# Recurrent stage: narrow score blocks, grouped sample products, modulations placed between weight tiles

## What was changed

- **Scores.** A chunk's 128 x 128 scores are divided into 32-wide parts (CW = 32, CG = 4). Levels of half-width 16 and less and the diagonal lie within the four diagonal blocks of 32: for each of these six, four matmuls of 32 x 32 over 128 rows, one in each column group. The levels of 32 and 64 are rectangles that need no mask: two matmuls of 32 x 32 and one of 64 x 64 into another bank, which ScalarE copies to `Am` in three pieces (`far`). VectorE masks 192 columns and sums them in four instructions, one for each 32 partitions. `Am` is zeroed once.
- **Order.** `levels(t+2)` stands behind `output(t)`; levels 0 and 1 stand ahead of the loop. Value units: (4, 5) ahead of the loop, the others in chunks 1, 3, 5 and 6. The next query tile is split at chunk 6.
- **Samples.** `sst` has a tile of its own and is loaded at the head's start. Its product has it as moving operand (256 columns) and spread queries `ecs` (32 columns for each sequence, 4 of them not zero) as stationary, in four column groups; the result is copied by ScalarE (`osb`) and summed over the groups by a matmul with `fold`. For the updates SP replicates the 32 rows of keys and of values to all four row groups by six DMAs; a selection `pick` makes two masked copies, and the 8 matmuls run in four row groups.
- **Modulations.** Units 9, 13, 17, 21: behind the decay gates, between and behind the two z tiles, behind the values of chunk 4. POOL asks for the first two weight sets between the z and v tiles.
- **DVE** waits for the previous head's store of the gated result ahead of the level differences, not at the head's end.

```diff
-        V_UNITS = {(0, 2): 17, (2, 4): 18, (4, 5): 19, (5, 6): 20, (6, 7): 22, (7, 8): 24, (8, 9): 25}
-        M_UNITS = [15, 16, 21, 23]
+        G_UNIT, Z_UNITS = 6, [10, 11, 12, 14, 15, 16]
+        V_UNITS = {(0, 2): 18, (2, 4): 19, (4, 5): 20, (5, 6): 22, (6, 7): 23, (7, 8): 26, (8, 9): 27}
+        V_CHUNK = {1: (5, 6), 3: (6, 7), 5: (7, 8), 6: (8, 9)}
+        M_UNITS = [9, 13, 17, 21]
 SP, head
-                    sp.wait_ge(s_lv, CH * (i + 1))
                     sp.dma_start(sst[:], A["state_gla"]...)
+                    sp.wait_ge(s_kT, 3 * i + 3)
+                    for j in range(1, CG):
+                        sp.dma_start(khT[CW * j:CW * (j + 1), NT, :], khT[0:TS, NT, :]).then_inc(s_krep, 16)
+                    sp.wait_ge(s_v, 7 * i + 7)
+                    for j in range(1, CG):
+                        sp.dma_start(v[CW * j:CW * (j + 1), NT, :], v[0:TS, NT, :]).then_inc(s_vrep, 16)
                     sp.wait_ge(s_st, 8 * i + 8)
 PE, levels
-                        for r, (a, b) in enumerate(todo):
-                            mm = nc.tensor.matmul(psL[0:n, ...], a, b, start=True, stop=True)
+                            for r in range(ND):
+                                key, query = (X[:, r + 2, :],) * 2 if r + 2 < NL else (kT, qT)
+                                for j in range(CG):
+                                    a = lo + CW * j
+                                    nc.tensor.matmul(psL[CW * j:CW * (j + 1), b, r * CW:(r + 1) * CW], key[:, a:a + CW], query[:, a:a + CW], start=True, stop=True)
+                            for j in (0, 2):
+                                nc.tensor.matmul(psL[CW * j:CW * (j + 1), f, ...], X[:, 1, a:a + CW], X[:, 1, a + CW:a + 2 * CW], ...)
+                            mm = nc.tensor.matmul(psL[0:2 * CW, f, CW:3 * CW], X[:, 0, lo:lo + 2 * CW], X[:, 0, lo + 2 * CW:lo + 4 * CW], ...)
 PE, head
-                    modulate(0)
-                    modulate(1)
+                    modulate(0)
+                    for m in range(2):
+                        weights(i, Z_TILE + m)
+                        for j in range(3):
+                            project(i, Z_UNITS[3 * m + j], Z_TILE + m, j)
+                        modulate(1 + m)
                     weights(i, V_TILE + 1)
                     project_v(0, 2)
                     project_v(2, 4)
+                    project_v(4, 5)
+                    modulate(3)
...
+                    for r in range(2):
+                        for j in range(CG):
+                            b = CG * r + j
+                            mm = nc.tensor.matmul(psO[CW * j:CW * (j + 1), 0:DV], ecs[:, CW * b:CW * (b + 1)], sst[:, b, :], start=(r == 0), stop=(r == 1))
+                    mm.then_inc(s_so, 1)
+                    pe.wait_ge(s_vrep, 48 * (i + 1))
+                    pe.wait_ge(s_khm, i + 1)
+                    for r in range(2):
+                        for j in range(CG):
+                            rows = slice(CW * j, CW * (j + 1))
+                            mm = nc.tensor.matmul(psL[:, j, r * DV:(r + 1) * DV], khm[rows, r, :], v[rows, NT, :], start=True, stop=True)
 ACT
+                    def far(t):
+                        A_(Am[0:CW, a, CW:P], psL[0:CW, f, 0:3 * CW], ACT.Copy)
+                        A_(Am[CW:2 * CW, a, 2 * CW:P], psL[CW:2 * CW, f, CW:3 * CW], ACT.Copy)
+                        A_(Am[2 * CW:3 * CW, a, 3 * CW:P], psL[2 * CW:3 * CW, f, 2 * CW:3 * CW], ACT.Copy).then_inc(s_off, 1)
 DVE, chunk
-                        V.tensor_reduce(Am[:, t % 2, :], tmp[:].rearrange("p l t -> p t l"), AX.X, ALU.add).then_inc(s_A, 1)
+                        for j in range(CG):
+                            rows = slice(CW * j, CW * (j + 1))
+                            last = V.tensor_reduce(Am[rows, t % 2, rows], md[rows].rearrange("p (l t) -> p t l", l=ND), AX.X, ALU.add)
```

More of the change, by code:

```diff
@@ L410, in gla @@
     MODS, MS, MW = 4, 2, 384
+    ND = NL - 1
     with ExitStack() as c:
@@ L550, in head @@
                             pool.dma_start(wm[:, kk, D:D + 512], parts[2][rows, parts[3]:parts[3] + 512]).then_inc(s_wm[kk], 16)
-                        if n == 1 and not last:
-                            load(i + 1, Q_TILE)
-                            load(i + 1, K_TILE)
-                            load_g2(i + 1)
+                    load(i, Z_TILE)
+                    load(i, Z_TILE + 1)
+                    load_mods(0)
+                    load(i, V_TILE)
+                    load(i, V_TILE + 1)
+                    load_mods(1)
+                    load_mods(2)
+                    if not last:
+                        load(i + 1, Q_TILE)
+                    load_mods(3)
+                    if not last:
+                        load(i + 1, K_TILE)
+                        load_g2(i + 1)
                 load_g2(0)
@@ L812, in head @@
                     copy_v(2, 4)
+                    copy_v(4, 5)
+                    far(0)
                     copy_keys(0)
-                    copy_v(4, 5)
+                    far(1)
                     copy_keys(1)
@@ L823, in head @@
                         A_(Gs[:, :, t * P:t * P + n], psO[:, 0:2 * n].rearrange("p (a t) -> p a t", a=2), ACT.Copy).then_inc(s_oev, 1)
-                        if t == 5 and not last:
+                        if t + 2 < NT:
+                            far(t + 2)
+                        if t == 6 and not last:
                             high(i + 1, Q_TILE, V_UNITS[(8, 9)] - UNITS)
@@ L944, in head @@
                             dve.wait_ge(s_o, CH * i + t - 1)
-                        V.tensor_reduce(Am[:, t % 2, :], tmp[:].rearrange("p l t -> p t l"), AX.X, ALU.add).then_inc(s_A, 1)
+                        for j in range(CG):
+                            rows = slice(CW * j, CW * (j + 1))
+                            last = V.tensor_reduce(Am[rows, t % 2, rows], md[rows].rearrange("p (l t) -> p t l", l=ND), AX.X, ALU.add)
+                        last.then_inc(s_A, 1)
                         dve.wait_ge(s_up, NT * i + t + 1)
@@ L952, in head @@
                             V.scalar_tensor_tensor(state[:, t % 2, :], state[:, (t - 1) % 2, :], dec[:, t:t + 1], psK[:, 0:DV], ALU.mult, ALU.add).then_inc(s_st, 1)
-                        if t in (1, 2):
-                            keep_mods(t + 1)
+                        if t == 3:
+                            dve.wait_ge(s_krep, 48 * (i + 1))
+                            dve.wait_ge(s_fold, CG)
+                            for r in range(2):
+                                last = V.tensor_scalar(khm[:, r, :], khT[:, NT, :], pick[:, r:r + 1], None, ALU.mult)
+                            last.then_inc(s_khm, 1)
                         if t == 4:
                             place_mods()
-                        if t == 5 and not final:
+                        if t == 6 and not final:
                             low_part(i + 1, Q_TILE)
```

174 lines of the change are left out of this document (96 added, 78 removed).

## The computation

```python
q, k, v, z, glow = jnp.split(h @ w_in, [...], axis=-1)      # h: normed, modulated input
logg = log_sigmoid(glow @ w_g2 + b_g) / 16
# per chunk of tokens, cum = cumsum(logg)
o_inter = einsum('bthk,bhkv->bthv', qc * exp(cum), s)
attn    = einsum('bthk,bshk,btshk->bhts', qc, kc, exp(where(causal, cum_t - cum_s, -inf)))
o_intra = einsum('bhts,bshv->bthv', attn, vc)
s_new   = exp(last) * s + einsum('bshk,bshv->bhkv', kc * exp(last - cum), vc)
out = (rms_norm(o) * silu(z)) @ w_out
```

## The kernel as it stood

| | us |
|---|---|
| median of 3 runs (1923.95 to 1933.78) | 1925.84 |
| profiled execution | 1923.99 |
| its span | 1922.4 |
| recurrent stage in it, from the end of the low-rank gate product to the last sum of squares | 104 to 723 |

### One profiled run, no edit

One profiled execution on the slowest core, in us unless ns is written; L12 is line 12 of the kernel. 1 busy time (PEld: TensorE's weight loads), 2 busy tenths in 40 slices (PEclk: granted clock), 3 DMA queues, 4 the chain that ended last, 5 costly groups with the idle time before them and its releaser, 6 DMA issues. The chain is left out here.

```text
span 1922.4 us, 30766 instructions
## 1 busy us (share of the span) xinstructions
PE 1627.1 (85%) x9707; PEld 1312.5 (68%) x9707; DVE 719.4 (37%) x1314; ACT 693.6 (36%) x1209; POOL 234.2 (12%) x406
## 2 busy tenths in 40 slices
PE   5298798888979885959799898998979889798698
PEld 3087687877868765956567565666756667566598
DVE  4526526534635644341331414123151321414421
ACT  2433134125114213144434444443453434444411
POOL 0011001001001100002103112030211303111000
PEclk7699978978979977989899899998999989899799
DMA  7222224123222214232312223222231312223243
GB/s 308 98 77 88 69 68 132 34 86 111 71 68 79 99 47 145 89 132 82 93 35 77 75 60 90 60 62 64 62 89 59 92 35 75 75 63 95 86 123 90
DMA packets 126779, 165.53 MB, mean 86 GB/s; under 512 B 13939, under 2 KB 99346, under 8 KB 125691
## 3 DMA queue, kind: packets, MB, share of 16 engines
q0 software_dynamic: 25136, 79.34, 13.3%
q1 hardware_dynamic: 90634, 72.30, 12.1%
q10 hardware_dynamic: 10944, 12.98, 1.9%
HBM read 131.19 MB, written 33.37 MB: 86 GB/s over the span
## 5 line engine op out<-in xcount | busy, mean ns | idle before, releaser
L1394 PE MATMUL at_psP<-B,w 128*128 128x352 f32 x768 | 236.8, 464 | 16.1 <-ACTq L1562 16.1
L1394 PEld LDWEIGHTS at_psP<-B,w 128*128 128x128 f32 x768 | 145.2, 191 | 96.3 <-issue 20.0
L1371 POOL DMA_DIRECT2D at_vc<-in_cache_v x256 | 138.2, 540 | 283.1 <-issue 283.1
L1097 PE MATMUL op_ps<-op_G_high,op_w_high 128*128 128x352 f32 x384 | 128.2, 334 | 35.9 <-DVE op_G_low L1167 31.1
L567 PE MATMUL gl_psP<-Hh,gl_w_high 128*128 128x352 f32 x384 | 131.6, 343 | 3.1 <-issue 1.5
L1403 PE MATMUL at_psP<-w,B 128*128 128x128 f32 (+1 forms) x1152 | 132.4, 275 | 0.0
L1403 PEld LDWEIGHTS at_psP<-w,B 128*128 128x128 f32 (+1 forms) x1152 | 129.6, 183 | 2.7
L567 PE MATMUL gl_psP<-Hl,gl_w_high 128*128 128x352 f32 x384 | 128.8, 335 | 0.0
L567 PE MATMUL gl_psP<-Hh,gl_w_low 128*128 128x352 f32 x384 | 128.5, 335 | 0.0
L1097 PE MATMUL op_ps<-op_G_low,op_w_high 128*128 128x352 f32 x384 | 126.2, 329 | 0.0
L1097 PE MATMUL op_ps<-op_G_high,op_w_low 128*128 128x352 f32 x384 | 126.0, 328 | 0.0
(11 more groups left out here) (273 smaller groups left out, 3038.7 us busy)
## 6 DMA issues: line engine op xcount, KB each, us to landing
at_kc<-in_cache_k SPq DMA_DIRECT2D x256, 64.0 KB, 1.9
at_vc<-in_cache_v POOLq DMA_DIRECT2D x256, 64.0 KB, 2.2
w<-in_w_in_a POOLq DMA_DIRECT2D x24, 512.0 KB, 5.3
gl_wm<-in_ada_w_b POOLq DMA_DIRECT2D x16, 512.0 KB, 4.9
scr_xT<-B ACTq DMA_DIRECT2D x1, 4224.0 KB, 26.6
B<-scr_xT SPq DMA_DIRECT2D x8, 528.0 KB, 3.8
scr_x1T<-B SPq DMA_DIRECT2D x8, 528.0 KB, 5.1
B<-scr_x1T SPq DMA_DIRECT2D x8, 528.0 KB, 3.8
```

The lines of the kernel that those rows point to most:

```text
L1097: mm = nc.tensor.matmul(ps[:, u % 2, 0:THIRD], ws[:, b, k, :], thirds(gs[:, k, :])[j], start=(k == 0 and n == 0), stop=(k == KC - 1 and n ...
L1371: pool.dma_start(vc[:, bass.ds(n, 1), :], A["cache_v"][bass.ds(page, 1), :, bass.ds(i, 1), :].rearrange("n p h d -> p (n h) d")).then_inc( ...
L1394: mm = nc.tensor.matmul(psP[:, unit % 2, 0:THIRD], w[name][:, k, :], thirds(src[:, k, :])[unit % 3], start=(k == 0), stop=(k == KC - 1))
```

## On the chip

New time over old: 0.9312, so faster.

The kernel after the change takes 1794.47 us (median of four executions), beside 1924.89 for the kernel before, run with it: a ratio of 0.9312, 95% interval 0.9277 to 0.9347. One of the four executions took 1923.62 us at a granted clock of 0.81, where the others had 0.93; the ratio and its interval leave it out. The forecast was 1822, range 1785 to 1860. The direction and the mechanism were right; the saving was 130 us where 103 had been worked out. The profiled execution took 1793.7 us around a span of 1792.2, so its own saving is 1924.0 - 1793.7 = 130.3.

What follows compares the result with a forecast made beforehand. TensorE's own order (work, gaps, low-clock stretches) was taken to bound the four-head recurrent stage. Savings of 24.3 us a head, 97 for four, plus 5.4 for projections made 103: 1924 to 1821, given as 1822, range 1785 to 1860.

Steps and rivals of the forecast that it cites:

- sample section: Between a head's last chunk output and the next head's first projection: 5.9 us instead of 19.6, 13.7 saved a head.
- first projection behind it (three heads): First projection after the sample section: 5.0 us instead of 6.8, 1.8 saved in each of three heads.
- modulations, values' weights: Modulations spread between weight tiles so their waits are covered, less 1.8 us waiting for values' weights: 8.4 saved a head.
- gaps in the chunk loop: TensorE's idle time in the chunk loop: 4.8 us go, 5.2 come, so -0.4 a head.
- scores: Score block of each chunk: 1.45 us instead of 1.78, at 27 ns a record; 2.6 saved a head.
- the section under 7 us: Sign that the forecast is right: the sample section of a head takes under 7 us.
- the two gaps: Signs: about 4 us idle before chunk 7's output, about 1.8 us before the values' projections.
- the lower end: Score block's low estimate: four column groups at once, 12 ns a record, 0.65 us a chunk.
- The upper end: Score block's high estimate: 32-column records one after another on one group, 37 ns apart, 2.0 us a chunk.
- the rival that one of them doesn't overlap: Sample section: row or column groups don't overlap, or replicas land late; 1866 us, half of it 1844; chance 0.09.
- the other way of that rival: Opposite of the low clock spreading (chance 0.09): sample section wholly at the high level, 3 us a head back.
- the narrow scores load the array too little: Chunk loop, low-clock rival: thin scores help the low clock spread; 14 or 28 us, 1836 to 1850; chance 0.09.

Runs made afterwards that it cites:

- groups_in_turn: Changed kernel, but all near score products of one column group are issued before the next group's: 1819.7 us, +25.2 us.
- scores_undone: Changed kernel with the 16 full-width score records a chunk, one product and single sum over 1024 elements put back: 1817.3 us, +22.8 us.
- scores_twice: Changed kernel with every narrow 32-column score product issued a second time: 1809.7 us, +15.2 us.
- state_stationary: Changed kernel with the state again as stationary operand with 4 moving columns, updates still in row groups: 1816.4 us, +21.9 us.

## Looking back

### Why the prediction was right, and 27 us too high

Per head, by the prediction's steps, in us saved. First the second head, from its first sum-of-squares product to the next head's (156.6 us before, 123.8 after), then the mean of the four heads, which differ by where the low level fell:

| step | forecast | second head | where from | mean of four |
|---|---|---|---|---|
| sample section | 13.7 | 14.8 | 19.6 to 4.80 | 13.5 |
| first projection behind it (three heads) | 1.8 | 2.9 | 6.8 to 3.90 | 1.1 |
| modulations, values' weights | 8.4 | 6.6 | see below | 7.6 |
| gaps in the chunk loop | -0.4 | +0.6 | see below | +0.8 |
| scores | 2.6 | 7.4 | 8 x (1.78 - 0.86) | 7.4 |
| sum | 26.1 | 32.3 | head: 32.8 | 30.1; stage: 30.4 |

So the 27 us by which the forecast was too high are the scores (4.8 a head, 19 us) and 8.7 us behind the stage; what the other steps missed, up and down, cancels. Of its signs, the section under 7 us (at most 6.7) and the two gaps held; the score block (0.86 us for 1.2 to 1.7) and the heads (123.8 to 125.6 us, the last 114.5, for 127 to 130) came out below.

The sample section in the first, third and fourth head, and the way from the values' weights to the chunk loop in the second and third:

```profile
217.82:224.51 6.69, 6.13 (x40) 3.81 (x40) 2.11 (x6) 0.77 (x2) 0.00 (x0) 0.50 0.03 8
466.98:473.68 6.70, 6.14 (x41) 3.81 (x41) 2.12 (x6) 0.77 (x2) 0.00 (x0) 0.50 0.04 11
587.15:591.20 4.05, 3.49 (x40) 2.32 (x40) 1.28 (x5) 0.77 (x2) 0.00 (x0) 1.00 0.14 43
288.68:305.95 17.27, 17.27 (x136) 16.37 (x140) 14.50 (x30) 8.82 (x11) 2.02 (x4) 0.90 0.38 120
412.05:427.82 15.77, 15.77 (x136) 14.87 (x140) 14.50 (x30) 8.71 (x11) 2.02 (x4) 1.00 0.37 132
```

- **Scores: the term that was mis-sized.** The forecast took 27 ns a record and 1.45 us a block. Measured: the 52 near records start within some 0.6 us, 12 ns each, which was the lower end, "four groups at once scale with the columns"; the block is 0.86 us. That is 0.59 x 32 = 19 us of the 27. The upper end came from four records that one wouldn't call a run, and "the layout changes twice or three times" was a guess where the rows offered none; they show the change to the 64-wide far product and out of it in the 0.25 us from 319.67 to 319.93 (L659). The Trainium skill ("TensorE: Matmul & The Clock Gate", Back-to-back issue gap) puts the floor at about 25 ns from start to start. These runs agree with it inside one column group (23 ns) and not across four (12, and 9 for the added ones): the measurement decides.
- **Groups: right, and a little dearer than charged.** Wholly at the low level (first and third head) 16 state records take 1.93 us and 16 updates 2.09, 121 and 131 ns each, against the 112 that I took for both; at the high level (fourth head) 1.07 and 1.15, 67 and 72 ns, against 56. The section is 6.69, 4.80, 6.70 and 4.05 us in the four heads, 5.6 on average; 5.9 was forecast. Undone one at a time these products cost 21.9 and 20.6 us, 10 and 13.5 of it through the clock; the rival that one of them doesn't overlap is ruled out. The Trainium skill ("TensorE: Matmul & The Clock Gate", Part 3: Packing small matmuls) says that a weight load overlaps running products only when the row group differs. The state products, the scores and the modulations share all rows and differ in column group, and they overlap, loads included (the window 319.07:319.93 holds 55 records of products and 55 of loads); groups_in_turn, which takes just that difference away between neighbours, costs 25 us.
- **Modulations: right, the second head excepted.** All 28.3 us of waiting went, and the new wait is 1.84 us (forecast 1.8). I booked 1.4 us more for projections no longer slowed. In three of the four heads that held: the way from the values' weights to the chunk loop takes 15.8 us at 1.00. In the second the window 288.68:292.60 is at 0.58, and the same way takes 17.3. There 20.7 us hold two modulations and five tiles of values where 23.8 held two and four, 2.8 each: 5.9 saved; and 0.7 for the wait in the loop.
- **Gaps: right.** 4.22 us ahead of output 7 (4.0), 0.79 new at the keys' turning (1.2); the 0.36 us behind that stood there before. The wait ahead of output 5 went, too: 1.77 us in this head, where I had booked 1.2 as the mean of all.
- **VectorE: one size wrong, without effect.** I priced a sum over 192 elements at 0.42 us by elements; it takes 0.486, and the product 0.354 for 0.3. With the state that is 2.8 us a chunk, more than TensorE's 2.4 in a chunk without a projection; but such a chunk has neighbours of 5.3 us, and the only three waits for it stand ahead of output 7.
- **Clock: right on average.** With the gap ahead of them, the first and third head's sections ran wholly at the low level and the projections behind them at 0.69 (5.5 us); the second head's ran at 0.76 and 1.00, the other way of that rival; the last head, without a gap, ran its section at 1.00. The projections' mean is 5.0 us, as forecast. That the narrow scores load the array too little isn't shown: their blocks run at the high level, and the busy time at the low level is 47.2 us with them, 34.9 without (scores_undone) and 35.0 with twice as many (scores_twice).
- **Behind the stage: a term that I had at nothing.** 1207.2 us before, 1198.5 after, the same work. The trace of before has one wait of 7.2 us there, in the attention's scores for a cache block (`PE at_psS L1430 <- DMA at_kc<-in_cache_k: 7.2, 1, 7.2`), which the one of after lacks. None of the twelve later traces has it. Why it goes isn't settled: no run separates it.

The parts undone one at a time cost 22.8 + 29.7 + 3.5 + 21.9 + 20.6 = 98.5 us, not 130: the early states cost 31 once nothing hides them, so the sum of single undoings isn't the saving. Besides, none of them undoes the 8.7 us behind the stage, and the new order of the chunk loop and VectorE's later wait for the store were not tested by themselves.

### What to carry to other kernels

Small products should be put so that neighbours in the order of issue stand in different column groups (or row groups), and priced by the columns over the number of groups at once; the spacing is to be read from starts and from busy over count, never from a record's mean length. A wait of TensorE of some us costs more than its length where the clock stays low through what follows: three gaps of 4.2 us ahead of thin work cost 14 us of busy time besides. Take such a wait away first, and look what its cover had hidden. One execution's mean clock doesn't say what a wait cost: see where the low stretches lie, in every head, before one head is taken for all. Before an early load is booked at its wait, ask which other gap hides it anyway.

### What the hardware showed that I had not expected

- f32 records of 32 stationary and 32 moving columns: 12 ns from start to start across four column groups, 9 ns for added repeats, 23 ns inside one group.
- 16 products over 32 rows each, at the low level: 7.19 us on one row group, 2.09 on four.
- With 4 moving columns the clock fell from 1.00 to 0.50 while TensorE waited at most 0.56 us at a time (state_stationary, last head, 604.5 to 611.8 us).
- A sum of six numbers for each of 32 results on 32 partitions takes 486 ns with the six 32 elements apart and 344 ns side by side; four of them take as long as one over eight numbers for 128 results on 128 partitions (1942 ns).
- The same products took 14.3 us less of TensorE's busy time when three gaps of 4.2 us went, the granted clock of the stage going from 0.94 to 0.98.
